# Eight-head attentions by pairs of heads: three-term scores on two partition halves, unstaged queries, a ring of sixteen rows

**Trace summary.** The page is one execution under the profiler, slowest core; times in us unless marked ns, Lnnn a source line. Parts: engine busy times, 40 slices in busy tenths (PEclk is TensorE's granted clock), DMA queues, the critical chain, the costliest instruction groups (busy, mean ns, idle before and its releaser), DMA issues. The chain is left out here.

```text
span 3229.4 us, 40985 instructions
## 1 busy us (share of the span) xinstructions
PE 2743.8 (85%) x13680; PEld 2185.2 (68%) x13680; DVE 2103.4 (65%) x4302; ACT 1588.9 (49%) x3077; POOL 1126.8 (35%) x965
## 2 busy tenths in 40 slices
PE   5999788798979997888989798994889698994887
PEld 3877566677868775667877575773767575773766
DVE  4472388688434624868865358887767358887866
ACT  3221276588422114758863226572864326572861
POOL 0010177455001003765530003972631003982631
PEclk9999899899989997999999899997989899997999
DMA  3343210100324321000022100110022100110022
GB/s 107 108 143 100 88 38 7 40 1 12 132 67 144 122 69 53 26 17 23 1 105 79 52 21 23 46 37 23 1 112 78 59 20 23 47 37 23 1 86 79
DMA packets 90752, 181.93 MB, mean 56 GB/s; under 512 B 12552, under 2 KB 27912, under 8 KB 90504
## 3 DMA queue, kind: packets, MB, share of 16 engines
q1 hardware_dynamic: 74124, 150.69, 14.4%
q10 hardware_dynamic: 16416, 28.61, 3.0%
HBM read 149.87 MB, written 33.33 MB: 57 GB/s over the span
## 5 line engine op out<-in xcount | busy, mean ns | idle before, releaser
L695 PE MATMUL ps<-w_hi,hh 128*128 128x512 f32 (+1 forms) x640 | 243.1, 380 | 24.1 <-DVE w_lo L580 12.0
L1277 POOL TENSOR_SCALAR a_prob<-a_prob,a_ratio 128x1024 f32<-128x1024 f32 x64 | 72.0, 1125 | 508.5 <-DVE a_ratio L1236 505.9
L695 PE MATMUL ps<-w_lo,hh 128*128 128x512 f32 (+1 forms) x640 | 240.4, 376 | 0.0
L1699 PE MATMUL ps<-o_w_hi,hh 128*128 128x512 f32 x512 | 212.8, 416 | 32.5 <-DVE o_w_lo L1623 32.5
L695 PE MATMUL ps<-w_hi,hl 128*128 128x512 f32 (+1 forms) x640 | 239.3, 374 | 0.0
L2138 DVE TENSOR_SCALAR_CACHE_REDUCE select_rows<-masks,select_cuts 128x640 bf16<-128x640 f32 (+7 forms) x268 | 233.3, 874 | 0.2
L1699 PE MATMUL ps<-o_w_lo,hh 128*128 128x512 f32 x512 | 206.7, 404 | 0.0
L1699 PE MATMUL ps<-o_w_hi,hl 128*128 128x512 f32 x512 | 206.3, 403 | 0.0
L974 POOL TENSOR_SCALAR b_prob<-b_prob,b_recip 128x1024 f32<-128x1024 f32 x128 | 144.3, 1127 | 170.5 <-DVE b_recip L939 168.0
L1679 POOL TENSOR_TENSOR o_rstd<-o_rstd,nhalf 128x1 f32<-128x1 f32 x56 | 46.7, 833 | 420.3 <-DVE o_rstd L1560 240.6
L1225 DVE CUSTOM_DVE_ANT_0 a_prob<-ps,a_bias 128x1024 f32<-128x1024 f32 x128 | 151.4, 1220 | 53.0 <-PE ps L1362 51.4
(11 more groups left out here) (350 smaller groups left out, 8216.3 us busy)
## 6 DMA issues: line engine op xcount, KB each, us to landing
w_early<-in_w_in SPq DMA_DIRECT2D x108, 256.0 KB, 2.8
ada_w<-in_w_ada ACTq DMA_DIRECT2D x96, 256.0 KB, 2.7
w_raw<-in_w_in SPq DMA_DIRECT2D x84, 256.0 KB, 2.7
xcur<-aq SPq DMA_DIRECT2D x16, 512.0 KB, 3.8
y<-xcur SPq DMA_DIRECT2D x16, 512.0 KB, 4.1
a_bias<-bias_tiles SPq DMA_DIRECT2D x8, 960.0 KB, 4.8
bq<-in_w_out SPq DMA_DIRECT2D x12, 512.0 KB, 4.1
closing_rows<-in_w_out SPq DMA_DIRECT2D x12, 512.0 KB, 4.5
```

Of the source, the lines that this page charges most:

```text
L695: mm = nc.tensor.matmul(o, lhs, rhs, start=(k == 0 and i == 0), stop=(k == K - 1 and i == 2))
L1699: mm = nc.tensor.matmul(o, lhs, rhs, start=(k == 0 and i == 0), stop=(k == K - 1 and i == 2))
```

**Starting point.**

| what | value |
| --- | --- |
| time, median of 3 runs | 3238.22 us (3235.09 to 3243.04) |
| the profiled execution: its time, its span | 3231.08 us, 3229.4 us |
| busy share: TensorE, VectorE, ScalarE, GpSimd | 85%, 65%, 49%, 35% |
| granted TensorE clock, mean of the profiled execution | 0.932 |
| first exponential of each `b_` phase to its last, layer 0 | 594.4 to 784.1 us |
| first exponential of `x_` to its last, first layer of the second block | 2240.7 to 2372.5 us |
| starts of the first three maxima of `b_`, layer 0 | 593.16, 596.78, 600.40 us |
| VectorE on one split tile of 128x512 (line 916), mean | 679 ns |

**Reference program.**

```python
def gqa_attention(q, k, v):               # first block: 8 query heads, 2 key heads, head size 64
    q = q * (d ** -0.5)
    def block(qblk):                      # 128 queries at a time
        sc = jnp.einsum('bgrqd,bgkd->bgrqk', qblk, kt).astype(jnp.float32)
        p = jax.nn.softmax(sc, axis=-1).astype(vt.dtype)
        return jnp.einsum('bgrqk,bgkd->bgrqd', p, vt)

def sparse_attention(q, k, v, q_idx, k_idx, w_idx):   # second block: 8 query heads, 1 key head
    ...
        sc = jnp.einsum('bthd,btkd->bthk', qb, k_sel).astype(jnp.float32) * attn_scale
        sc = jnp.where(valid[:, :, None, :], sc, -jnp.inf)
        p = jax.nn.softmax(sc, axis=-1).astype(v.dtype)
        return jnp.einsum('bthk,btkd->bthd', p, v_sel)
```

**Change tried.**

`heads_phase` goes over pairs of heads. Rows alternate between the two heads of a pair: row g is head 2p + g % 2. Queries are transposed 128 columns at a time straight from their tile, which puts the two heads on partitions 0 to 63 and 64 to 127; keys are copied once to both halves. Hi and lo are split as the transposed bank leaves PSUM. The score has three terms (hi·hi, hi·lo, lo·hi) of 64 partitions each, for both heads, so 12 matmuls into four banks for two rows with 1024 keys, and the scores of a pair of rows are issued together once both rows before have been read. In the non-causal phase too VectorE now writes the negated scores to SBUF with the reduction (with a zero column added), and the exponential reads them there. The ring of rows grows from 10 to 16; the transposes of a group of four rows begin 8 rows after 4n instead of 5, and its output is read after 13 instead of 10. All key heads are staged at the start of the phase.

```diff
-    QB, RING, SLOTS, NS = 4, 10, 4, 4
+    QB, RING, SLOTS, NS = 4, 16, 4, 4
...
+    TURN, READ = 8, 13
...
+    def rows_in(n):
+        return [8 * (n // 2) + 2 * i + n % 2 for i in range(QB)]
...
-    START = -5
-    END = NB + 11
+    for p in range(NP):
+        lead = -5 if p == 0 else 2 * T * p - 8
+        if group_of.index(group_of[p]) == p:
+            stacks.append((("k", group_of[p]), lead))
+            lead += 1
+        stacks.append((("q", p), lead))
+    START, END = -5, NB + 14
...
-            plan[QB * n + 5 + j // per].append(("attn", n, j))
+            plan[QB * n + TURN + j // per].append(("attn", n, j))
...
             def _(act):
                 def take(e):
+                    act.wait_ge(turned, number[e] + 1)
                     if e[0] == "stack":
...
+                        nc.scalar.activation(stack(z)[:, 0, side * BANK:(side + 1) * BANK], ps[:, bank(e), :], ACT.Copy,
+                                             scale=scale_of(z)).then_inc(stk_hi, 1)
...
-                    nc.scalar.activation(prob(g), src, ACT.Exp, bias=nm[:, g % NS:g % NS + 1], scale=sign,
+                    nc.scalar.activation(prob(g), prob(g), ACT.Exp, bias=nm[:, g % NS:g % NS + 1], scale=-1.0,
                                          accum_out=sums[:, g % NS:g % NS + 1]).then_inc(exped, 1)
...
             def _(dve):
...
+                        dve.wait_ge(stk_hi, moved[e])
+                        nc.vector.scalar_tensor_tensor(stack(z)[:, 1, cols], ps[:, bank(e), :], scale_of(z),
+                                                       stack(z)[:, 0, cols].bitcast(F32), ALU.mult,
+                                                       ALU.subtract).then_inc(stk_lo, 1)
...
                 def shift(g):
-                    dve.wait_ge(scored, g + 1)
+                    dve.wait_ge(scored, g // 2 + 1)
...
-                        nc.vector.tensor_reduce(out, ps[:, pair:pair + 2, :].rearrange("p b n -> p (b n)"), AX,
-                                                ALU.max, negate=True).then_inc(shifted, 1)
+                    nc.vector.tensor_tensor_reduce(out=row_view(prob(g), g), in0=score_view(g), in1=added,
+                                                   scale=-1.0, scalar=3.0e38, op0=ALU.add, op1=ALU.min,
+                                                   accum_out=nm[:, g % NS:g % NS + 1]).then_inc(shifted, 1)
...
                 def scores(g):
-                    h, qb = divmod(g, T)
+                    p, qb = divmod(g // 2, T)
...
                     if g >= 2:
-                        pe.wait_ge(shifted if causal else exped, g - 1)
+                        pe.wait_ge(shifted, g)
...
                     for b in range(2 if kn > BANK else 1):
-                        o = ps[:, 2 * (g % 2) + b, 0:w]
                         cols = slice(b * w, (b + 1) * w)
-                        nc.tensor.matmul(o, q, where["k", group[h], "hh"][:, cols], start=True, stop=False)
-                        mm = nc.tensor.matmul(o, q, where["k", group[h], "ll"][:, cols], start=False, stop=True)
+                        for i, (qe, ke) in enumerate([(0, 0), (0, 1), (1, 0)]):
+                            for m in range(2):
+                                rows = slice(m * HD, (m + 1) * HD)
+                                mm = nc.tensor.matmul(ps[:, 2 * m + b, 0:w], q_st[rows, qe, tok], k_st[rows, ke, cols],
+                                                      start=(i == 0), stop=(i == 2))
                     mm.then_inc(scored, 1)
...
-                    if 0 <= g + 1 < NB:
+                    if g % 2 and 0 <= g + 1 < NB:
                         scores(g + 1)
```

More of the change, by code:

```diff
@@ L696, in _, with heads_phase, pair_of, half_of @@
                         mm.then_inc(bank_done, 1)
-def heads_phase(nc, env, tag, groups, heads, y_of, bias=None, load=(), ahead=()):
+def heads_phase(nc, env, tag, groups, queries, group_of, y_of, bias=None, load=(), ahead=()):
     causal = bias is not None
     ps, ident = env["ps"], env["ident"]
-    QB, RING, SLOTS, NS = 4, 10, 4, 4
[L705 to L708, removed]
-    def query_tile(g):
-        return g % T
+    QB, RING, SLOTS, NS = 4, 16, 4, 4
+    NP = len(group_of)
+    NB, NSB, NG = 2 * T * NP, 4 * NP, len(groups)
+    TURN, READ = 8, 13
+    def query_tile(g):
+        return g % (2 * T) // 2
+    def pair_of(n):
+        return n // 4
+    def half_of(n):
+        return n // 2 % 2
+    def group_at(n):
+        return group_of[pair_of(n)]
+    def rows_in(n):
+        return [8 * (n // 2) + 2 * i + n % 2 for i in range(QB)]
+    def group_with(g):
+        return 2 * (g // 8) + g % 2
     def keys(g):
@@ L716, in tiles @@
     def tiles(n):
-        return QB * (n % 2 + 1) if causal else T
+        return QB * (half_of(n) + 1) if causal else T
     def tile_lo(n, j):
-        return max(0, j - QB * (n % 2)) * P if causal else 0
+        return max(0, j - QB * half_of(n)) * P if causal else 0
     stacks = []
[L723 to L730, removed]
-    START = -5
-    END = NB + 11
+    for p in range(NP):
[5 more added lines that the diff above has]
+    START, END = -5, NB + 14
     plan = {g: [] for g in range(START, END + 1)}
@@ L739, in heads_phase @@
         for j in range(tiles(n)):
-            plan[QB * n + 5 + j // per].append(("attn", n, j))
+            plan[QB * n + TURN + j // per].append(("attn", n, j))
     order = [e for g in range(START, END + 1) for e in plan[g]]
     number = {e: i for i, e in enumerate(order)}
[L743 to L757, removed]
+    rank = {e: i for i, e in enumerate([e for e in order if e[0] == "attn"])}
+    moved = {e: i + 1 for i, e in enumerate([e for e in order if e[0] == "stack"])}
     last_tile = [number["attn", n, tiles(n) - 1] + 1 for n in range(NSB)]
     last_rank = [rank["attn", n, tiles(n) - 1] + 1 for n in range(NSB)]
+    stack_of = {what: z for z, (what, _) in enumerate(stacks)}
     with ExitStack() as c:
@@ L763, in sb @@
             return c.enter_context(nc.sbuf_tensor(unique(tag + name), shape, dt))
-        stk = sb("stack", [P, Z, S], F32R)
-        vv = sb("values", [P, len(groups), T, P], F32R)
+        key_st = sb("key_stack", [P, NG, 2, S], F32R)
+        query_st = sb("query_stack", [P, 2, 2, S], F32R)
+        vv = sb("values", [P, NG, T, P], F32R)
         pr = sb("prob", [P, RING, S])
-        stg = sb("stage", [P, 3, T, 2 * HD])
+        stg = sb("stage", [P, NG, T, 2 * HD])
+        zero = sb("zero", [P, 1])
         ath = sb("attn_t_hi", [P, SLOTS, BANK], F32R)
@@ L774, in heads_phase, with stack, scale_of, bank @@
         o_lo = sb("o_lo", [P, BANK])
-        where = {}
-        for z, ((what, i, kind), _) in enumerate(stacks):
-            where[what, i, kind] = stk[:, z, :]
+        def stack(z):
+            what, i = stacks[z][0]
+            return key_st[:, i, :, :] if what == "k" else query_st[:, i % 2, :, :]
+        def scale_of(z):
+            return 1.0 if stacks[z][0][0] == "k" else HD ** -0.5
+        def bank(e):
+            return 4 + number[e] % 3
+        def score_view(g):
+            pair = 2 * (g % 2)
+            kn = keys(g)
+            if kn > BANK:
+                return ps[:, pair:pair + 2, 0:kn // 2]
+            return ps[:, pair, 0:kn]
+        def row_view(row, g):
+            kn = keys(g)
+            return row.rearrange("p (b n) -> p b n", b=2) if kn > BANK else row
+        def prob(g):
+            return pr[:, g % RING, 0:keys(g)]
         with Phase(nc) as ph:
[L780 to L783, removed]
+            (staged, turned, stk_hi, stk_lo, v_hi, v_lo, scored, shifted, exped, recip, normed, th_done, tl_done,
+             pv_done, o_read, o_sum, y_done, zeroed) = [ph.sem(tag + n) for n in (
+                 "staged", "turned", "stk_hi", "stk_lo", "v_hi", "v_lo", "scored", "shifted", "exped", "recip", "normed",
+                 "th_done", "tl_done", "pv_done", "o_read", "o_sum", "y_done", "zeroed")]
             y_in = ph.sem(tag + "y_in")
@@ L792, in _ @@
                     sp.dma_start(dst, src).then_inc(sem, 16)
[L794 to L823, removed]
             @ph.block.scalar
             def _(act):
[L827 to L838, removed]
@@ L840, in take @@
                 def take(e):
+                    act.wait_ge(turned, number[e] + 1)
                     if e[0] == "stack":
-                        if e[2] == 0:
-                            act.wait_ge(turned, number[e] + 1)
-                            nc.scalar.activation(stk[:, e[1], 0:BANK], ps[:, bank(e), :], ACT.Copy).then_inc(stk_act, 1)
+                        _, z, side = e
+                        what, p = stacks[z][0]
+                        if what == "q" and p >= 2:
+                            act.wait_ge(scored, T * (p - 1))
+                        nc.scalar.activation(stack(z)[:, 0, side * BANK:(side + 1) * BANK], ps[:, bank(e), :], ACT.Copy,
+                                             scale=scale_of(z)).then_inc(stk_hi, 1)
@@ L852, in close @@
```

(97 more changed lines are left out.)

14 lines of the change are left out of this document (4 added, 10 removed).

**Predicted.** TensorE was taken to bound the first block's rows, with no engine full in the causal phases. Net gains of 16 us in the first block and 8 us in the causal phases gave 3214 us, range 3178 to 3245 us.

**Effect.** The kernel needs nearly the same time, 0.38% less.

| kernel | median us (runs) | ratio to before, 95% interval |
| --- | --- | --- |
| before | 3239.04 (3234.46 to 3246.75, 9 runs) | |
| changed | 3227.97 (3219.43 to 3231.47, 9 runs) | 0.9962 (0.9949 to 0.9974) |

The changed kernel is 11 us faster, 0.4%. The profiled execution of the changed kernel took 3227.75 us with a span of 3226.0 us; that of before took 3231.08 us, some 8 us under its median, so the two spans differ by 3.4 us only. The four calls of `heads_phase` can be cut out of both traces: from ScalarE's first staging of keys to the first rounding of weights by the stage behind, as these tile rows of the changed kernel give them for layer 0 (name, count, min/median/max ns, first and last start).

A forecast was written before the change was run, and what follows sets the result against it.

The forecast's parts named there:

- the first rows of each `b_` call: Start of each first-block phase: rows 3.6 us apart because scores wait for exponentials; some 5 us gained per phase.
- the causal calls: Both causal phases: ScalarE and VectorE lose about 5 us of staging each; less the longer tail, 4 us gained per phase.
- this mechanism: First-block scores: twelve 64-row matmuls, two side by side, cost about 0.75 us a row instead of 0.92 us.
- The step between rows: First-block rows: from 3.01 to near 2.9 us, with a 0.5 us hole per pair; 6 us gained per phase.
- The change of key head: First-block phases, where TensorE falls to 16.67 of 20 us: gives back some 3 us per phase.
- The end: Tail of each first-block phase: transposes three rows later add three steps of about 2 us, 6 us lost.
- The rival of the prediction: Pairs sharing four banks: waits pass round three engines, `b_` rows stay at 3.0 us, about 3254 us; chance of slower 0.13.

**Why the prediction was right in its direction and wrong in its size.**

The prediction was 3214 us, 24 us faster; measured were 3228 us and 11 us. The direction held, the gain was under half. Two steps failed: the first rows of each `b_` call, where a gain of 5 us was forecast and 1.8 us were lost, and the causal calls, where 8 us were forecast and none was measured.

**What made the kernel faster is that TensorE has less score work: three terms in place of four. What ate most of the gain is the longer end of each call.** Cut out of the traces, the rows of the four calls became 32 us shorter and their ends 23 us longer. With the fourth term back in the changed kernel, and nothing else, it took 3260.6 us: 33 us more than with three terms, and 22 us more than the kernel before. In the traces of that run the rows of the four calls together were within 1 us of before, and the ends 20 us longer. So three terms give 33 us, and the rest of the change (pairs, later transposes, no staging) costs 22 us, nearly all of it at the ends, although the rest has the gain at the change of key head in it too (25.9 us for those eight rows, 31.5 us before). The prediction had this mechanism for the `b_` calls: 12 matmuls of 64 rows, two side by side, in place of 8 of 128 rows for two rows. It took 0.75 us a row, and the trace shows 0.8 us, where it was 0.92 us before. The Trainium skill, page "TensorEngine Tiling (Array Packing)", section "Available Configurations", lists two row tiles of 64 rows each; the trace agrees that two such matmuls run at once, twelve of them in 1.59 us.

**The step between rows came out by luck.** Forecast were 2.9 us a row, a gain of 0.1 us and 6 us per call, from a hole of 0.5 us per pair on VectorE. The hole is there, 0.49 us. But the 3.01 us from which the gain was reckoned is the mean over a whole call, with the change of key head in it, which the forecast then counted once more. Away from it the step was 2.9 us already before (23.2 us for eight rows), so the forecast step was no gain at all. It became 2.76 us (22.1 us for eight rows). The size missed was VectorE's own work: 18.04 of 20 us at 2.9 us a row is 2.6 us, not 2.7; less 0.08 us of staging and with half of the hole that gives 2.8 us. The six blocks of eight rows away from the start and the change of key head gained 5.8 us per `b_` call, so the 6 us of the sum held by two errors that cancel. One of these blocks, rows 40 to 47, gained nothing; why is open.

**The change of key head** was forecast at 3 us per call and gave 6.9 us (31.5 to 24.6 us). It was a wait, not work: TensorE stood 4.42 us for a bank that VectorE freed behind a staging. In the kernel before, moving two stacks of the second key head a few rows forward removed it and gave 3222.7 us, as fast as the whole change.

**The first rows: the step that failed in the first block.** Forecast were 5 us gained per call, as scores no longer wait for exponentials and the rows were 3.6 us apart. Measured: the first eight rows went from 22.1 to 23.7 us, and the time to the first exponential from 8.9 to 9.2 us, together 1.8 us worse. There was less to gain than the forecast took, for only the first three steps before were of 3.6 us, and the eight rows took 2.8 us each, less than in mid-phase. And the new start has its own costs. The later transposes leave TensorE with nothing but scores until row 8; it was busy for 9.99 and 14.37 of 20 us (12.65 and 19.47 us before), the granted clock of those stretches was 0.67 and 0.72 (0.76 and 0.89 before), so part of them at the lower of its two levels, 1.2 GHz, and the twelve matmuls of a pair took 2.93 us in place of 1.67 us. With eight idle matmuls after the scores of each of the first five pairs the clock was 0.84 and 0.97 there and the first eight rows took 20.8 us. So the clock accounts for 2.8 of the 6.8 us between forecast and result. The other 4 us no run takes apart. What is seen there is the chain: VectorE reads two rows (2.4 us), then waits for twelve matmuls (1.7 us at the full clock), and twice for ScalarE's copy of the values (1.50 and 1.75 us in the start).

**The end** was forecast at 6 us per call and measured 6.2, 6.2, 4.2 and 6.5 us; this term was right. Two further runs bear it out: in the changed kernel one more step of delay lengthened the end by 1.8 us, and in the kernel before two steps lengthened it by 4.3 us. One step less in the changed kernel took off 0.7 us only.

**The causal phases: the other step that failed.** Forecast were 8 us for both, measured 0 (one call 2.5 us shorter, the other 2.5 us longer, in one execution). The estimate took 5 us per call from the staging that ScalarE lost. The rows did fall by 5.9 and 4.2 us, but not by this alone: with the fourth term back in the changed kernel the staging is still gone, and the rows of the two calls span 131.5 and 131.7 us, against 131.8 and 132.2 us before and 126.0 and 128.0 us with three terms. So here too the gain goes with the score work of TensorE, though no engine is full there. In the `b_` calls four terms cost more in the paired form than in the stacked one (1.02 against 0.92 us a row), so a saving from the staging may be hidden in this; its share is open. Then the forecast deducted the longer tail and set down 4 us a call, where 5 us less a tail of 6 us is -1 us. With the ends 4.2 and 6.5 us longer nothing was left.

**The sum by these terms:** rows and change of key head -32 us, ends +23 us, in all -9 us in the traces against 11 us in the medians. The forecast had -48 us (twice 6 + 3 + 5 = 14 us in the first block, and in the second twice 10, the 4 us that it set down and the 6 us of the end) and +24 us.

**The rival of the prediction**, that waits between three engines eat the gain of a pair, was not what happened in mid-phase, but it is close by. With the same matmuls and the transposes one step later or earlier the kernel took 3284 and 3267 us. The copies of the group's output then fell before the next scores, TensorE and VectorE waited behind them, and eight rows took 23.7 and 23.6 us.

**What to carry to other kernels.**

Count what a deeper pipeline moves to its two ends: three more steps of delay cost 4 to 6.5 us at the end of each call here, four times, seven tenths of what the rows gained, and the emptied start gave nothing back, in part because TensorE's clock fell in it. Before a kernel is rebuilt, look at the one stretch where its busiest engine stands still: here a 4.42 us wait on one bank, removed by moving two stacks in the plan, was worth as much as the new scheme. Take the step between rows from a stretch of mid-phase and not from the mean of a phase, or a hole in it is counted twice. When rows go in pairs, a shift of the schedule by one step can move long copies to the wrong side of the scores; a shift by a whole pair should not, but no run here tried it.

**What the runs showed that was not expected.**

A delay of one step in either direction cost 39 to 56 us in a kernel of 3228 us, with no work added: 1.5 us in most eights of rows in mid-phase of a `b_` call, with two copies of 0.6 us in ScalarE's order as the place that the waits point to.

Work that is thrown away can shorten a phase: 40 matmuls of 128x512 more per call made the `b_` calls 2.7 and 2.8 us shorter, at a granted clock of 0.97 in place of 0.72 in their second 20 us, and the first 24 rows of the `x_` calls 2.2 and 4.0 us longer.
